# Merged activations laid out by blocks of 512 tokens, and each expert weight slot loaded by one transfer

**Trace summary.** How to read it: one execution, slowest core, us unless ns; L and a number is a source line. 1 busy time by engine, 2 the same in 40 slices (tenths; PEclk the granted TensorE clock), 3 DMA queues, 4 the chain that set the end, 5 groups by cost and what they waited for, 6 DMA issues and landing times. The chain is left out here.

```text
span 2595.5 us, 53626 instructions
## 1 busy us (share of the span) xinstructions
PE 2379.0 (92%) x22387; PEld 1896.0 (73%) x22387; DVE 1674.4 (65%) x2471; ACT 1105.1 (43%) x1933; POOL 793.6 (31%) x511
## 2 busy tenths in 40 slices
PE   4999999999997999999889799998999996999997
PEld 2778777788886888888878666666877884566664
DVE  4744468976563565656477566666886876666664
ACT  3310033344431565656455455553123221666664
POOL 2222245454442444544123200002200000545553
PEclk7999999999998998999999999999999997999998
DMA  7234434444434233322143611104756445999994
GB/s 302 100 134 138 139 109 150 146 143 143 147 123 168 60 101 88 89 77 77 49 144 101 164 34 32 30 12 158 240 159 225 167 146 222 340 347 327 329 309 102
DMA packets 196193, 394.07 MB, mean 152 GB/s; under 512 B 39856, under 2 KB 105168, under 8 KB 182896
## 3 DMA queue, kind: packets, MB, share of 16 engines
q1 hardware_dynamic: 173776, 322.58, 37.1%
q0 software_dynamic: 12960, 36.59, 5.1%
q10 hardware_dynamic: 9216, 31.46, 3.0%
HBM read 294.57 MB, written 106.48 MB: 155 GB/s over the span
## 5 line engine op out<-in xcount | busy, mean ns | idle before, releaser
L99 PE MATMUL ps_in<-h_t_low,w_in_high 128*128 128x512 f32 x960 | 381.3, 397 | 0.0
L100 PE MATMUL ps_in<-h_t_high,w_in_low 128*128 128x512 f32 x960 | 374.2, 390 | 0.0
L101 PE MATMUL ps_in<-h_t_high,w_in_high 128*128 128x512 f32 x960 | 373.9, 390 | 0.0
L99 PEld LDWEIGHTS ps_in<-h_t_low,w_in_high 128*128 128x128 f32 x960 | 180.4, 188 | 47.6 <-issue 9.3
L1269 POOL TENSOR_TENSOR wkv_levels<-wkv_nt,level_mask 128x1024 f32<-128x1024 f32 x60 | 140.7, 2364 | 231.9 <-ACT wkv_nt L1214 231.9
L101 PEld LDWEIGHTS ps_in<-h_t_high,w_in_high 128*128 128x128 f32 x960 | 180.2, 188 | 38.3
L100 PEld LDWEIGHTS ps_in<-h_t_high,w_in_low 128*128 128x128 f32 x960 | 180.4, 188 | 34.8
L508 ACT COPY p_row<-ps_in 128x512 f32<-128x512 f32 x72 | 42.1, 589 | 288.3 <-PE ps_in L101 244.5
L330 POOL CAST w_in_high<-w_in_tile 128x1024 fp32r<-128x1024 f32 x40 | 47.9, 1198 | 340.4 <-PE ps_in L101 339.1
L3106 PE MATMUL ps_xy<-w_tile,hidden_turned 128*128 128x512 f32 x272 | 125.1, 603 | 12.1 <-DMA w_tile<-in_w 10.8
L2243 POOL TENSOR_TENSOR fin_y<-fin_y 128x1024 f32<-128x1024 f32 x6 | 15.6, 2600 | 363.6 <-DMA fin_y<-wkv_y 363.6
(11 more groups left out here) (432 smaller groups left out, 6288.9 us busy)
## 6 DMA issues: line engine op xcount, KB each, us to landing
merged_t<-in_w SPq DMA_DIRECT2D x36, 1024.0 KB, 11.4
w_tile<-in_w SPq DMA_DIRECT2D x34, 1024.0 KB, 14.6
w_now<-in_w SPq DMA_DIRECT2D x30, 1024.0 KB, 13.9
wkv_in<-front_area SPq DMA_DIRECT2D x24, 1024.0 KB, 5.0
w_in_tile<-in_w_in SPq DMA_DIRECT2D x40, 512.0 KB, 3.6
front_area<-in_w_ada SPq DMA_DIRECT2D x8, 2048.0 KB, 9.5
p_t<-p_mixed ACTq DMA_DIRECT2D x24, 512.0 KB, 3.3
gates<-p_mixed ACTq DMA_DIRECT2D x16, 768.0 KB, 4.0
```

Of the source, the lines that this page charges most:

```text
L99: nc.tensor.matmul(out, w[0], x[1], start=start, stop=False)
L100: nc.tensor.matmul(out, w[1], x[0], start=False, stop=False)
L101: return nc.tensor.matmul(out, w[0], x[0], start=False, stop=stop)
```

**Timings so far.**

- time, median of 3 runs: 2588.1 us (2587.7 to 2592.88)
- span of the profiled execution (its own time isn't recorded apart from the span): 2595.5 us
- mean granted TensorE clock: 0.963
- busy: TensorE, VectorE, ScalarE, GpSimd: 92%, 65%, 43%, 31%
- moved by DMA, mean rate: 394.07 MB, 152 GB/s
- DMA busy from 2300 to 2400 us: 0.95, at 335 GB/s
- w13 loads into `merged_t` / `w13_now`: issues, size, median to landing: 36, 1024 KB, 11.4 us / 30, 1024 KB, 13.9 us

**Task.**

```python
x = x + gate1 * ((g_a * y_a + g_b * y_b) @ w_out)
h2 = rms_norm(x, norm2) * (1 + scale2) + shift2
x = x + gate2 * hier_moe(h2, ...)

# in hier_moe, for blocks of 128 rows of one expert each:
def expert_block(args):
    xblk, e = args
    gt, up = jnp.split(xblk @ w13[e], 2, axis=-1)
    return (jax.nn.silu(gt) * up) @ w2[e]
```

**Modification.**

`merged_t` is laid out as 128 x 3 x 8 x 512 in place of 128 x 8 x 1536. A slot in it is then 16 KB on end in each partition, where it was 8 pieces of 2 KB. Each w13 slot, in `merged_t` or not, is loaded by one transfer of 2 MB in place of two of 1 MB, with one semaphore in place of two. The load waits until both halves of the slot were split. The splitting itself stays in halves.

```diff
-                    nc.vector.tensor_tensor(merged[:, df, cols(n)], ps[:, u % 2], gate[:, u % GB], ALU.mult).then_inc(m["gated"], 1)
+                    nc.vector.tensor_tensor(merged[:, n, df], ps[:, u % 2], gate[:, u % GB], ALU.mult).then_inc(m["gated"], 1)
...
 def w13_slot(merged, n):
-    return merged[:, :, NB * n:NB * n + NB]
+    return merged[:, n]
...
-        tile = lambda t: merged[:, :, P * t:P * t + P]
+        tile = lambda t: merged[:, t // PER, :, P * (t % PER):P * (t % PER) + P]
...
-                for h in range(2):
-                    sp.dma_start(w13_slot(merged, n)[:, DF // 2 * h:DF // 2 * h + DF // 2], dram["w13"][n + 1, :, DF // 2 * h:DF // 2 * h + DF // 2]).then_inc(consts["w13_in"][n][h], 16)
+                sp.dma_start(w13_slot(merged, n), dram["w13"][n + 1]).then_inc(consts["w13_in"][n], 16)
...
-            def load_w13(t, b, h, e, first=False):
+            def load_w13(t, b, e, first=False):
                 if not first:
                     u = t - SLOTS if isinstance(t, int) else t - 2
                     if split(u, b):
-                        sp.wait_ge(m["w_lo"], halves(u, h))
+                        sp.wait_ge(m["w_lo"], halves(u, 1))
                     else:
                         sp.wait_ge(m["h_full"], u + 1)
                     alone(sp, m["unread"])
-                at = w13_at[slot(t, b)]
-                src = dram["w13"][bass.ds(e, 1), :, ks(h)].rearrange("a p k f -> p (a k) f")
-                sp.dma_start(at[:, ks(h)], src).then_inc(w13_in[slot(t, b)][h], 16)
+                src = dram["w13"][bass.ds(e, 1)].rearrange("a p k f -> p (a k) f")
+                sp.dma_start(w13_at[slot(t, b)], src).then_inc(w13_in[slot(t, b)], 16)
...
-        merged = s.sb("merged_t", [P, DF, TOK])
-        consts["room"] = merged[:].rearrange("p k t -> p (k t)")
+        merged = s.sb("merged_t", [P, NT, DF, NB])
+        consts["room"] = merged[:].rearrange("p n k t -> p (n k t)")
```

More of the change, by code:

```diff
@@ L2367, in gate_unit @@
                     dve.wait_ge(m["gated"], u + 1)
-                    nc.vector.tensor_tensor(merged[:, df, cols(n)], merged[:, df, cols(n)], gate[:, u % GB], ALU.add).then_inc(m["added"], 1)
+                    nc.vector.tensor_tensor(merged[:, n, df], merged[:, n, df], gate[:, u % GB], ALU.add).then_inc(m["added"], 1)
             def mean(j):
@@ L2944, in _ @@
             for t in [0] + list(range(NT + 1, SLOTS + 1)):
-                for h in range(2):
-                    load_w13(t, t % 2, h, t, first=True)
+                load_w13(t, t % 2, t, first=True)
             no = list(range(OWN))
@@ L2951, in _ @@
                     no += [sp.value_load(block_i[0:1, b:b + 1], min_val=0, max_val=EXPERTS - 1) for b in range(STATIC - OWN)]
-                after = [(t, 0), (t, 1)] if t >= 1 and not split(t, t % 2) else []
+                after = [t] if t >= 1 and not split(t, t % 2) else []
                 if split(t + 1, 1):
-                    after += [(t + 1, 0), (t + 1, 1)]
-                for u, h in after:
+                    after.append(t + 1)
+                for u in after:
                     if u + SLOTS < STATIC:
-                        load_w13(u + SLOTS, u % 2, h, no[u + SLOTS])
+                        load_w13(u + SLOTS, u % 2, no[u + SLOTS])
                 if 1 <= t < STATIC - 1:
@@ L2963, in body @@
                 for b in range(2):
-                    for h in range(2):
-                        load_w13(ts[b], b, h, e[b])
+                    load_w13(ts[b], b, e[b])
                 for b in range(2):
@@ L3075, in into_hidden @@
                     pe.wait_ge(m["hidden"], t - 1)
+                if plain:
+                    pe.wait_ge(w13_in[slot(t, b)], slot_turn(t, b))
                 for h in range(2):
-                    if plain:
-                        pe.wait_ge(w13_in[slot(t, b)][h], slot_turn(t, b))
-                    else:
+                    if not plain:
                         pe.wait_ge(m["w_lo"], halves(t, h))
@@ L3148, in weights_high @@
             def weights_high(t, b, h):
-                act.wait_ge(w13_in[slot(t, b)][h], slot_turn(t, b))
+                act.wait_ge(w13_in[slot(t, b)], slot_turn(t, b))
                 if isinstance(t, int) and t == FIRST_SPLIT:
@@ L3365, in encoder @@
         wkv_scan(nc, dram, consts)
-        consts["w13_in"] = [[s.sem(f"moe_w13_in{n}{h}") for h in range(2)] for n in range(NT + 4)]
-        merged = s.sb("merged_t", [P, DF, TOK])
-        consts["room"] = merged[:].rearrange("p k t -> p (k t)")
+        consts["w13_in"] = [s.sem(f"moe_w13_in{n}") for n in range(NT + 4)]
+        merged = s.sb("merged_t", [P, NT, DF, NB])
+        consts["room"] = merged[:].rearrange("p n k t -> p (n k t)")
         mla_project(nc, dram, consts)
```

**After the run.** The edit cost 0.58% of the run time.

| | before | after |
|---|---|---|
| time, median of 6 runs each | 2590.49 us (2587.62 to 2598.94) | 2612.51 us (2599.27 to 2616.2) |
| ratio to before, 95% interval | | 1.0058 (1.0034 to 1.0083) |
| span of the profiled execution | 2595.5 us | 2609.2 us |
| DMA busy, rate, 2235 to 2500 us | 0.98, 341 GB/s | 0.91, 319 GB/s |

By the ratio the kernel is slower by 0.58% (0.34 to 0.83%), about 15 us. The medians lie further apart, 22.0 us, as single runs spread over 11 us before and 17 us after.

The account below looks back on a forecast made before the run. It took the chain of waits through the scatters to bound the expert stage while weights stream in. From 2588.1 us it took 6 (some 3 for merged loads, perhaps as much again for single transfers): 2582 us, range 2569 to 2597.

Parts of the forecast that it names:

- What bounds the stage: Expert stage while weights stream in: the chain of waits runs through the scatters, 12.08 us a block against 10.02 without loads.
- twelve blocks: The stretch of the expert stage from 2330.80 to 2475.71 us, 144.91 us long, with scatters on the chain of waits.
- 24.7 us: Most that faster loading could win over twelve blocks of the expert stage, at some 2.06 us a block.
- The cost of a load: On the weight queue, larger pieces move 2.7% cheaper, 2.63 against 2.70 us a MB, 0.23 us a block.
- so 6 us in all: Expert stage: some 3 us from merged loads, and perhaps as much again from one 16 KB transfer on all slots.
- The later start of a load: Weight loads: the first half starts 3.4 us later, but is wanted six blocks on and the queue has a backlog then.
- The way to the other side: Larger weight pieces ahead of the scatters' small ones: twelve scatters each grow 0.8 us, giving 2598 us; slower had chance 0.23.

**Why the prediction was wrong: it priced the weights' transfers, and the scatters behind them set the pace.**

The main cause: the change made the kernel 0.58% (0.34 to 0.83%) slower, because weights loaded in 16 KB pieces hold up the scatters and gathers that share the engines with them. A scatter of a block's results took 11.6 us in place of 10.4; with the same single transfers cut into 2 KB pieces, and everything else of the change but its layout kept, it took 9.4, and the kernel 1.0002 of the time before (0.9973 to 1.0031). Each scatter waits for the one before it, so this line set the pace of the expert stage, 12.10 us a block in place of 11.50. With that wait alone taken away, by sending every second block to another array (the output then lacks those blocks), the changed kernel kept its 16 KB pieces and took 0.9990 of the time before (0.9966 to 1.0014). The kernel before with the same wait taken away took 0.9993 (0.9968 to 1.0017), so without that wait the two agree.

- *What bounds the stage.* The prediction read from the chain of waits that ended last that the scatters set 12.08 us a block in twelve blocks, against 10.02 us without loads. As a reading of that stretch it held. As a sum to be won, 24.7 us, it didn't: with the scatters' wait for the one just before them taken away, the kernel before gained nothing that can be measured, as TensorE then waited 25.5 us for w2, the second weights. These were on the chain before too, ahead of the twelve blocks, with loads of 16.83 to 19.92 us that the prediction left out.
- *The cost of a load.* It took larger pieces to be cheaper for the weight queue. In the two profiled executions they were: 2.54 us a MB after, 2.65 before, about 0.3 us on the 3.15 MB of a block. How much of this the pieces give is open, as two forms with the same 8 KB pieces had 2.54 (loads at the later start) and 2.64 (at the earlier).
- *The step that failed* is the next one: "so 6 us in all", which booked this saving to the end of the kernel. It treated the engines as a shared rate of bytes. But the chain ran through the time that one scatter takes to land, and that time grew, from 10.4 to 11.6 us, while a byte of the weights got cheaper. After the change the engines were less busy, 0.91 in place of 0.98 of the stretch from 2235 to 2500 us: they sat idle while the line of scatters went its way.
- *What the larger pieces did buy.* The w2 loads land in 13.8 us, not 16.2, and TensorE's wait for them fell from 10.8 us to 0.7. Its wait for gathered rows grew from 11.7 to 32.1 us.
- *The later start of a load.* The prediction took it to be harmless, since a slot is wanted six blocks on. The runs agree: one transfer with the later wait in 2 KB pieces took 1.0002 of the time before (0.9973 to 1.0031), and two 8 KB transfers with the later wait 1.0002 (0.9972 to 1.0032).
- *The way to the other side.* The prediction named it, larger pieces ahead of the scatters', at 0.8 us on twelve scatters, 2598 us, as the less likely case. The mechanism was right and the size too small: the median scatter grew by 1.2 us, and the line was on the chain for twenty blocks. Its evidence was thin, though: one scatter of 10.57 us among 2 KB pieces and one of 12.86 behind 8 KB pieces, where others of the same trace took 12.26 us among the former (at 2343.47 us) and 11.36 behind the latter (at 2451.33).

The size of the pieces shifts waiting from one side to the other. In 2 KB pieces a scatter took 9.4 us, and w2 19.4. In the mix of 2 and 8 KB of the kernel before, these were 10.4 and 16.2; in 16 KB pieces, 11.6 and 13.8. The pieces of 2 KB gave no faster kernel, as TensorE then waited 30.3 us for w2 instead. The Trainium skill, in "DMA: Bandwidth & Descriptors", section "Queues, rings and completion order", says that each transfer engine takes turns between its queues, a whole packet at a time. The traces agree in that with larger packets on the weight queue the other queue's transfers land later; the turns themselves no trace here shows.

Not settled is how much of the loss belongs to the step from 8 to 16 KB. The new layout with two 8 KB transfers for a slot took 1.0039 (1.0012 to 1.0066) with the old, earlier start and 1.0002 (0.9972 to 1.0032) with the later one, and these intervals overlap. In the latter form GpSimd waited 105.9 us for its scatters, nearly the 108.3 of the changed kernel, and yet 25 blocks took 287.63 us, where they took 287.56 in the kernel before and 302.57 in the changed one; a scatter took 10.9 us there. So the total of a wait isn't what is lost.

**What to carry to other kernels.**

Before making a background load's pieces larger, see which transfers share the engines with it and whether a line of small ones, each waiting for the last, is on the chain; if it is, price the change by what one of those takes to land and by what stands next on the chain, not by MB. Look also at what waits next: here smaller pieces freed the scatters and made the second weights late, so the kernel before, with its mix of pieces, was about as fast as any form that was run.

**What the runs showed of the hardware.**

The size of the weights' pieces moved waiting from one queue to the other: from 2 KB (w13 in single transfers of 2 MB) to 16 KB, a scatter went from 9.4 to 11.6 us to landing and a gather from 9.4 to 12.5, while a w2 load, in 8 KB pieces in all of them, went from 19.4 to 13.8.

With no scatter waiting for its neighbour, the same was seen at nearly the same rate: beside pieces of 16 KB, at 344 GB/s, a scatter took 14.9 us, a gather 18.7 and a w2 load 17.9; beside the mix of 2 and 8 KB, at 346 GB/s, about 10, 11.2 and 18.7.

Full transfer engines were no sign of harm, nor idle ones of health: they were 0.98 busy in the faster kernel and 0.91 in the slower one, in the same stretch.
